# Token mixers of a two-layer trunk: top-k rounds spread over the stream, GpSimd's division and mask moved to ScalarE and VectorE

## The edit

GpSimd no longer divides by the sums of A, B and C and no longer adds B's mask. Heads 0 to 3 are multiplied by the inverse of the sum on VectorE in one instruction, heads 4 to 7 on ScalarE in four, one for each head; TensorE's transposes wait for each half by itself. VectorE adds the mask, in one instruction of all heads. The eight top-k rounds of each tile no longer run as one loop with pieces between pairs of rounds: tile 0's are placed at three points of the GA product (4, 3 and 1 rounds), tile 1's behind UQ's first piece (4), ahead of UKV's evacuation (2) and within it (2). With tile 1's rounds gone from there, the merges of YA follow B's scores directly. Some pieces are taken earlier or placed between steps. TensorE waits once for both rotary tiles ahead of TQ.

```diff
@@ GpSimd
-                for t in range(NT):
-                    normalise(l, "A", t, 8, smA[t][:, :, 0:NK[t]])
                 power((l, "lora"), cols(l, "lora"))
                 rope(l)
-                for t in range(NT):
-                    pool.wait_ge(mask_ready, at(l, "topk", t))
-                    pool.wait_ge(dve_freed[pair_banks(t)[-1][0]], at(l, "B", "scaled", t, pair_banks(t)[-1][0]))
-                    v = smB[t][:, :, 0:NK[t]]
-                    pool.tensor_tensor(v, v, score[:, t, 0:NK[t]].unsqueeze(1).to_broadcast([P, 8, NK[t]]),
-                                       ALU.add).then_inc(masked, mark(masked, l, "masked", t))
-                    pool.wait_ge(masked, at(l, "masked", t))
-                for t in range(NT):
-                    normalise(l, "B", t, 8, smB[t][:, :, 0:NK[t]])
-                for t in range(NT):
-                    normalise(l, "C", t, 8, smC[t][:, :, 0:NK[t]])
@@ ScalarE
+            def normalise(l, m, t, buf):
+                st = sstats[:, MIX[m], t]
+                act.wait_ge(inverse_ready, at(l, m, "inverse", t))
+                for hh in range(4, 8):
+                    act.activation(buf[:, hh, 0:NK[t]], buf[:, hh, 0:NK[t]], ACT.Copy, scale=st[:, 3, hh:hh + 1]).then_inc(
+                        probs_by_act, mark(probs_by_act, l, m, "P by act", t))
...
                 softmax(l, "A", 1, 8, S, smA[1], True)
+                normalise(l, "A", 0, smA[0])
                 evac(l, "PC", 0, 0, lambda b: [(tokC[:, 0, 0:336], b[:, 0:336], 1.0)])
                 relu(l, 0)
                 sp_.upto(l, "PC", 1, 2)
+                sp_.upto(l, "GA", 0, 0)
                 relu(l, 1)
-                sp_.upto(l, "GA", 0, 0)
                 evac(l, "PC", 1, 0, lambda b: [(tokC[:, 0, 336:672], b[:, 0:336], 1.0)])
+                normalise(l, "A", 1, smA[1])
...
                 sp_.upto(l, "YA", 1, 0)
+                sp_.upto(l, "GB", 0, 0)
                 take_out(l, "TK", TK(l))
-                sp_.upto(l, "GB", 0, 0)
                 softmax(l, "B", 0, 8, P, smB[0])
                 sp_.upto(l, "GB", 0, 1)
                 take_out(l, "TQ", TQ(l))
                 sp_.upto(l, "GB", 0, 2)
+                normalise(l, "B", 0, smB[0])
                 softmax(l, "B", 1, 8, S, smB[1], name="GB")
                 sp_.upto(l, "GB", 1, 0)
                 probs_out(l, "B", 0)
+                normalise(l, "B", 1, smB[1])
                 gates(l, "GB", 0)
...
-                softmax(l, "C", 0, 8, P, smC[0])
+                softmax(l, "C", 0, 8, P, smC[0], name="YB")
                 sp_.upto(l, "YB", 1, 0)
                 softmax(l, "C", 1, 8, S, smC[1], name="YB", b0=1)
+                normalise(l, "C", 0, smC[0])
                 sp_.upto(l, "GC", 1, 0)
+                normalise(l, "C", 1, smC[1])
                 probs_out(l, "C", 0)
@@ TensorE
             def turn_probs(l, m, t, buf):
-                pe.wait_ge(probs_ready, at(l, m, "P", t))
                 for i, (b, _, _) in enumerate(prob_jobs(m, NK[t])):
                     kt, g = i // 2, i % 2
+                    if i == 0:
+                        pe.wait_ge(probs_by_dve, at(l, m, "P by dve", t))
+                    if i == 1:
+                        pe.wait_ge(probs_by_act, at(l, m, "P by act", t))
...
+                pe.wait_ge(rope_step, at(l, "qrope1", "done"))
                 for i, (b, _, _) in enumerate(TQ(l)):
-                    pe.wait_ge(rope_step, at(l, f"qrope{i // 2}", "done"))
@@ VectorE
+            def normalise(l, m, t, buf):
+                inverse(l, m, t, 8, m == "A")
+                v = buf[:, 0:4, 0:NK[t]]
+                dve.wait_ge(inverse_ready, at(l, m, "inverse", t))
+                dve.tensor_tensor(v, v, sstats[:, MIX[m], t, 3, 0:4].unsqueeze(2).to_broadcast([P, 4, NK[t]]), ALU.mult).then_inc(
+                    probs_by_dve, mark(probs_by_dve, l, m, "P by dve", t))
+
+            def add_mask(l, t):
+                v = smB[t][:, :, 0:NK[t]]
+                dve.wait_ge(mask_ready, at(l, "topk", t))
+                dve.tensor_tensor(v, v, score[:, t, 0:NK[t]].unsqueeze(1).to_broadcast([P, 8, NK[t]]), ALU.add).then_inc(
+                    masked, mark(masked, l, "masked", t))
+                dve.wait_ge(masked, at(l, "masked", t))
...
-            def topk(l, t, name, b, k):
+            def topk(l, t, first, last):
                 sc = score[:, t, 0:NK[t]]
-                for r in range(TOPK // 8):
+                for r in range(first, last):
                     dve.max(top8[:, :], sc).then_inc(vector_step, mark(vector_step))
                     dve.wait_ge(vector_step, tally.total[vector_step])
                     dve.match_replace(sc, top8[:, :], sc, TAKEN).then_inc(vector_step, mark(vector_step))
                     dve.wait_ge(vector_step, tally.total[vector_step])
-                    if r % 2 == 1:
-                        sp_.toward(l, name, b, k)
...
-                inverse(l, "A", 0, 8, True)
+                normalise(l, "A", 0, smA[0])
...
                 index_scores(l, 0)
-                inverse(l, "A", 1, 8, True)
+                normalise(l, "A", 1, smA[1])
                 sp_.upto(l, "PC", 1, 2)
+                sp_.upto(l, "GA", 0, 0)
                 index_scores(l, 1)
-                sp_.upto(l, "GA", 0, 0)
                 evac(l, "PC", 1, 1, lambda b: [(tokC[:, 1, 336:672], b[:, 0:336], 1.0)])
+                topk(l, 0, 0, 4)
                 sp_.upto(l, "GA", 0, 2)
...
                 sp_.upto(l, "GA", 1, 1)
+                topk(l, 0, 4, 7)
                 weighed_low(l, "A", 1)
                 sp_.upto(l, "GA", 1, 2)
+                topk(l, 0, 7, 8)
...
                 sp_.upto(l, "UQ", 0, 0)
-                topk(l, 0, "UKV", 0, 0)
-                sp_.upto(l, "UKV", 0, 0)
+                topk(l, 1, 0, 4)
+                sp_.upto(l, "UQ", 0, 1)
                 for b in range(2):
                     evac(l, "UQ", b, 1, lambda bb: [(uq_dst(1, b), bb[:, 0:512 - 256 * b], 1.0)])
+                    sp_.upto(l, "UKV", 0, b - 1)
                 sp_.upto(l, "YA", 0, 0)
+                topk(l, 1, 4, 6)
                 for b in range(2):
                     evac(l, "UKV", b, 1, lambda bb: ukv(bb, 1, b))
+                    if b == 0:
+                        topk(l, 1, 6, 8)
...
                 scaled_scores(l, "B", 1, pair_banks(1), smB[1], biasB, HD ** -0.5)
-                topk(l, 1, "GB", 0, 0)
                 for t in range(NT):
                     merge(l, "YA", 0, t, True)
+                sp_.upto(l, "GB", 0, -1)
                 take_out(l, "TK", TK(l))
                 sp_.upto(l, "GB", 0, 0)
-                dve.wait_ge(masked, at(l, "masked", 0))
+                add_mask(l, 0)
                 masked_max(l, "B", 0, 8, P, smB[0])
...
                 sp_.upto(l, "GB", 0, 2)
-                dve.wait_ge(masked, at(l, "masked", 1))
+                add_mask(l, 1)
+                normalise(l, "B", 0, smB[0])
                 masked_max(l, "B", 1, 8, S, smB[1])
-                inverse(l, "B", 0, 8)
...
-                inverse(l, "B", 1, 8)
+                normalise(l, "B", 1, smB[1])
                 probs_out(l, "B", 0)
...
-                inverse(l, "C", 0, 8)
+                normalise(l, "C", 0, smC[0])
                 sp_.upto(l, "GC", 0, 0)
                 for t in range(NT):
                     merge(l, "YB", 1, t, False)
-                inverse(l, "C", 1, 8)
+                    sp_.upto(l, "GC", 0, 1 + t)
+                normalise(l, "C", 1, smC[1])
```

More of the change, by code:

```diff
@@ L408, in trunk @@
         probs_ready = sem("probs_ready")
+        probs_by_act = sem("probs_by_act")
+        probs_by_dve = sem("probs_by_dve")
         relu_ready = sem("relu_ready")
@@ L491, in upto @@
                 self.to(min(blocks[(l, name, b)].piece0 + k + 2, self.limit(l)))
-            def toward(self, l, name, b, k):
-                self.to(min(self.next + 1, blocks[(l, name, b)].piece0 + k + 2, self.limit(l)))
             def limit(self, l):
@@ L2131, in topk @@
                     dve.wait_ge(vector_step, tally.total[vector_step])
-                    if r % 2 == 1:
-                        sp_.toward(l, name, b, k)
-                dve.tensor_scalar(sc, sc, 0.5 * TAKEN, NEG, ALU.is_gt, ALU.mult).then_inc(
-                    mask_ready, mark(mask_ready, l, "topk", t))
+                if last == TOPK // 8:
+                    dve.tensor_scalar(sc, sc, 0.5 * TAKEN, NEG, ALU.is_gt, ALU.mult).then_inc(
+                        mask_ready, mark(mask_ready, l, "topk", t))
             for l in range(DEPTH):
```

## What the kernel has to compute

```python
h = rms_norm(x, norm_mix[layer])
(aq, ak, av, bq, bk, bv, iq, ik, iw, cq, ckv, kr, gate_logits) = jnp.split(h @ w_in[layer], split_points, axis=-1)
# A:
p = jnp.exp(s - m)
p = p / (jnp.sum(p, axis=-1, keepdims=True) + jnp.exp(sk - m))
# B, for each block of 128 queries; topk = 64 of 256 keys:
score = jnp.einsum('bqh,bqhs->bqs', iwb.astype(jnp.float32) * (IDX_HEADS ** -0.5), jax.nn.relu(logits))
score = jnp.where(key_chunk[None, None, :] <= qchunk[None, :, None], score, -jnp.inf)
_, idx = lax.top_k(score, topk)
...
p = jax.nn.softmax(s, axis=-1)
# C:
s = jnp.where(key_chunk[None, :] <= qchunk[:, None], s, NEG_INF)
p = jax.nn.softmax(s, axis=-1)
# merge:
merged = (gates[:, :, 0] * (o_a @ w_branch[layer, 0])
          + gates[:, :, 1] * (o_b @ w_branch[layer, 1])
          + gates[:, :, 2] * (o_c @ w_branch[layer, 2]))
x = x + merged @ w_out[layer]
```

## Baseline

| what | value |
| --- | --- |
| median of 3 runs | 2062.62 us (2062.03 to 2064.29) |
| the profiled execution | 2064.47 us, span 2062.7 us |
| PE busy | 1968.2 us (95%) |
| DVE busy | 1553.6 us (75%) |
| ACT busy | 1291.3 us (63%) |
| POOL busy | 110.0 us (5%) |
| mean granted TensorE clock | 0.986 |
| chain that ended last | PE 88%, DVE 4%, ACT 3%, issue 2%, DMA 2% |

### Its profile

The page is one execution under the profiler, slowest core; times in us unless marked ns, Lnnn a source line. Parts: engine busy times, 40 slices in busy tenths (PEclk is TensorE's granted clock), DMA queues, the critical chain, the costliest instruction groups (busy, mean ns, idle before and its releaser), DMA issues.

```text
span 2062.7 us, 28183 instructions
## 1 busy us (share of the span) xinstructions
PE 1968.2 (95%) x9434; PEld 1618.3 (78%) x9434; DVE 1553.6 (75%) x1753; ACT 1291.3 (63%) x1663; POOL 110.0 (5%) x98
## 2 busy tenths in 40 slices
PE   6998999999998988999889999999999999999998
PEld 5876778788887876778768888888888888888886
DVE  4776675554555776675579899898989989899897
ACT  3545654444443544654368787887778878778785
POOL 1131100000000131100000000000000000000000
PEclk9999999999999999999989999999999999999999
DMA  8342554455553342454359999999999999999994
GB/s 269 122 173 83 184 195 142 140 205 182 200 178 129 112 164 102 166 192 156 120 203 373 342 360 366 331 363 331 367 356 346 369 328 365 352 355 367 328 371 161
DMA packets 227907, 513.04 MB, mean 249 GB/s; under 512 B 8208, under 2 KB 19280, under 8 KB 227840
## 3 DMA queue, kind: packets, MB, share of 16 engines
q1 hardware_dynamic: 223584, 502.51, 68.2%
q0 software_dynamic: 2160, 7.52, 1.2%
q10 hardware_dynamic: 2096, 2.12, 0.3%
HBM read 511.05 MB, written 1.07 MB: 248 GB/s over the span
## 4 chain that ended last, share of the span: by engine, by line
PE 88%; DVE 4%; ACT 3%; issue 2%; DMA 2%; POOL 0%; SPq 0%; DVEq 0%; ACTq 0%; POOLq 0%
PE bank L824 15%; PE bank L830 15%; PE bank L825 15%; PE bank L1604 7%; PE bank L1610 7%; PE bank L1618 7%; PE bank L641 4%; PE bank L651 4%; PE bank L647 4%; PE bank L1631 2%; DVE wlo L470 2%; PE bank L776 2%; PE bank L792 2%; ACT whi L467 1%; PE bank L1653 1%
## 5 line engine op out<-in xcount | busy, mean ns | idle before, releaser
L470 DVE TENSOR_TENSOR wlo<-raw,whi 128x1024 fp32r<-128x1024 f32 (+3 forms) x958 | 1152.5, 1238 | 249.1 <-ACT whi L467 227.8
L467 ACT ACTIVATE whi<-raw 128x1024 fp32r<-128x1024 f32 (+3 forms) x958 | 995.5, 1056 | 292.8 <-PE bank L830 148.6
L824 PE MATMUL bank<-whi,xg_hi 128*128 128x512 f32 x896 | 354.5, 396 | 1.8 <-ACT whi L467 1.8
L825 PE MATMUL bank<-whi,xg_lo 128*128 128x512 f32 x896 | 349.2, 390 | 0.0
L830 PE MATMUL bank<-wlo,xg_hi 128*128 128x512 f32 x896 | 276.5, 390 | 0.0
L830 PEld LDWEIGHTS bank<-wlo,xg_hi 128*128 128x128 f32 x896 | 168.1, 188 | 36.3 <-DVE wlo L470 0.5
L824 PEld LDWEIGHTS bank<-whi,xg_hi 128*128 128x128 f32 x896 | 168.3, 188 | 36.0 <-ACT whi L467 2.6
L825 PEld LDWEIGHTS bank<-whi,xg_lo 128*128 128x128 f32 x896 | 168.4, 188 | 33.3
L1604 PE MATMUL bank<-whi,hT_hi 128*128 128x512 f32 (+3 forms) x576 | 154.4, 392 | 26.8 <-DVE merged L2081 16.8
L824 PE MATMUL bank<-whi,hidT_hi 128*128 128x512 f32 x448 | 175.1, 391 | 0.0
L825 PE MATMUL bank<-whi,hidT_lo 128*128 128x512 f32 x448 | 174.4, 389 | 0.0
(11 more groups left out here) (309 smaller groups left out, 2137.1 us busy)
## 6 DMA issues: line engine op xcount, KB each, us to landing
raw<-in_moe_w_gu SPq DMA_DIRECT2D x224, 1024.0 KB, 5.6
raw<-in_moe_w_down SPq DMA_DIRECT2D x112, 1024.0 KB, 5.6
raw<-in_w_in SPq DMA_DIRECT2D x34, 1024.0 KB, 4.9
raw<-in_ffn_w_gu SPq DMA_DIRECT2D x28, 1024.0 KB, 5.0
raw<-in_xa_wkv SPq DMA_DIRECT2D x16, 1024.0 KB, 5.1
raw<-in_ffn_w_down SPq DMA_DIRECT2D x14, 1024.0 KB, 4.8
raw<-in_w_branch SPq DMA_DIRECT2D x12, 1024.0 KB, 4.9
raw<-in_w_out SPq DMA_DIRECT2D x8, 1024.0 KB, 5.0
```

The costliest lines, as they stand in the source:

```text
L467: self.eng.activation(whi[:, ps, 0:size], src, ACT.Copy).then_inc(high_ready, mark(high_ready, "high", p))
L470: self.eng.tensor_tensor(wlo[:, ps, 0:size], src, whi[:, ps, 0:size].bitcast(F32), ALU.subtract).then_inc(low_ready, mark(low_ready, "low" ...
L824: pe.matmul(o, hi[:, k], wh, start=first and (c == 0 or outs[0] != outs[1]), stop=False)
L825: pe.matmul(o, lo[:, k], wh, start=False, stop=False)
```

## Timing with the edit

New time over old: 0.9872, so faster.

The kernel after took 2037.56 us (2035.28 to 2038.76, four runs) against 2062.57 us (2062.03 to 2064.29) for the kernel before: 25.0 us less, a ratio of 0.9872 with an interval of 0.9859 to 0.9886.

What follows compares the result with a forecast made beforehand. In the mixers TensorE was taken as the bound, losing time where VectorE comes late. Waits (33 us) and clock (10) gave 43, less 10 for new work: 33 us saved, 2030 us, range 2018 to 2046.

Steps and rivals of the forecast that it cites:

- Removed waits: Per layer, TensorE's waits for YA's first merge (8.4 us), UQ's evacuation (4.2), low parts (4.0) mostly go: 33 us in both.
- The clock: Mixer matmuls slowed by the low clock behind long waits speed up: 5 us a layer, 10 in both.
- New waits: In the mixers, VectorE's and ScalarE's added work, as around C's softmax, takes back 5 us a layer, 10 in all.
- The move off GpSimd: Without GpSimd's division beside them, VectorE's low-part subtractions in the mixers speed up: most of 4.0 us waiting a layer goes.

## Review

### Why the prediction was right in its direction and range, and where its steps missed

**The main cause.** The kernel became 25.0 us faster (2062.57 to 2037.56 us) because VectorE and ScalarE no longer held up TensorE in front of two bank handovers of each layer's mixers: TensorE's idle time in the mixers fell from 37.4 to 15.1 us. Three moves of order did it, each measured. Moving tile 0's top-k rounds from ahead of UQ's evacuation into the GA product took, by itself, 13.4 us off the kernel before, and the 4.2 us wait of each layer with it. Moving one piece of ScalarE's ahead of its take-out of C's transposed keys took 8.2 us off by itself. Taking tile 1's rounds out of the path to YA's first merge is worth 6 to 7 us in the new kernel: with them put back it took 2044.41 us and still gained 19.2 us. The whole new order with GpSimd's work left on GpSimd gained 21.2 us. The single gains sum to more than that, so they overlap in part; where is not shown.

**Removed waits: the sizes were right, one cause was half seen.** The prediction took 8.4, 4.2 and 4.0 us a layer, 33 us in both. After, the first two are gone and the third is 0.4, which is 32.4 us in both. But it put the whole 8.4 us down to tile 1's rounds. Their own time is about half: with the rounds back in the new kernel the wait was 3.3 us, and with only ScalarE's piece moved in the old kernel it fell to 4.6. Moving tile 1's rounds alone in the old kernel was not tried; it may well have ended the whole wait, as the stall lay between them. VectorE had stood still for 3.84 us between two rounds, waiting for a high part (its idle time named `ACT whi`), while ScalarE, idle for 10.41 us, waited for TensorE's transposes with that piece next in its program.

**The clock: over-sized.** The prediction added 10 us for matmuls that ran at the low clock behind the long waits, by rows in which four matmuls took 2.05 us behind a wait (granted clock 0.50) and 0.92 us later (1.00). In the mixers of both layers, from A's first score products to the last product of the output projection, the same 1972 matmuls took 7.2 us less (363.0 to 355.9). One low stretch stayed: in GA of layer 0, behind a wait of 2.89 us for a high part, four matmuls take 1.97 us, at a granted clock of 0.54.

```profile
101.23 1.97 PE L1601 MATMUL bank<-whi,hT_hi 128*128 128x512 f32 x4 [2.89 <-ACT whi L469]
```

At this place the kernel before took 1.47 us (clock 0.79), and had another slow group just ahead (1.50 us for four at 0.73, behind a wait of 2.44 us). In layer 1 there was less to win: 3.2 us, against 3.9 in layer 0, and not 5.

**New waits: right in size, put in the wrong place.** The prediction took 10 us for them in both layers. PE's idle time in the mixers fell by 22.3 us where 32.4 us of waits went, so 10.1 us came: `smC` 4.2, `qCT` 2.5, `whi` 1.6 more, the rest small. The largest lies where VectorE's mask (2.28 us) and product (0.69 us) now stand ahead of C's scores, not around C's softmax where the prediction looked; with mask and product left on GpSimd it was not there. That it came out as taken is luck, as it was not worked out from any wait.

**Outside the mixers: put at nothing.** The rest of the program took 3.3 us more in the profiled run, all of it in TensorE's busy time (1605.2 to 1608.5). Part is clock: at the start of layer 1, behind a wait of 1.86 us, the ninth to twelfth matmuls took 1.91 us for four, at a granted clock of 0.50, and 1.09 us at 1.00 before. Over the profiled runs of all eight kernels this untouched part took 1660.7 to 1665.6 us, and whether the change has a share in that is not shown.

**The move off GpSimd: the step was right as a mechanism, but its worth hangs on the order.** Beside one of GpSimd's idle products three of VectorE's subtractions took 6.53 us, against 3.12 us after. The four idle products put into each layer of the new kernel took 9.3 us of the 25.0, with TensorE's wait for low parts up from 0.4 us to 5.3 us in layer 0 and 5.6 in layer 1. Yet in the old order moving the work off GpSimd made the kernel 4.8 us slower: low parts gained 2.5 us a layer, but with the new wait for `smC` (2.1 us a layer) and smaller ones TensorE's idle time in the mixers rose by 2.3 us in all. In the new order the move is worth 4 to 5 us (21.2 against 25.0; the intervals of the two ratios overlap a little, and the idle time in the mixers, 9.4 against 7.5 us a layer, points the same way). So the step holds in the new order and not in the old, and most of the 25.0 us does not come from it.

The sum: 33 us were forecast and 25.0 measured, inside the range of 2018 to 2046 us. In the profiled spans (2062.7 to 2036.5 us) it is 32.4 us of waits removed and 7.2 for the clock, less 10.1 of new waits and 3.3 outside the mixers, 26.2 in all. The gap of some 7 us is thus 3 for the clock, 3 outside the mixers and 1 for the waits removed. Pieces placed between the exponentials of C were not tried by themselves.

Not every VectorE instruction beside GpSimd was held up: in the kernel before, a reduction over 128x1024 took 1.21 us inside GpSimd's 4.56 us mask, and 1.22 us after, with GpSimd idle. What sets it apart from the subtractions is not shown.

```profile
167.26 4.56 POOL L1261 TENSOR_TENSOR smB<-smB,score 128x2048 f32<-128x2048 f32 x1 [17.89 <-DVE score L2134]
...
169.44 1.21 DVE L2031 TENSOR_REDUCE sstats<-smB 128x8 f32<-128x1024 f32 x1
```

### What to carry to other kernels

When a wait ends at engine X, read X's own idle time inside the stretch before: here 3.84 of 8.4 us was X waiting for a third engine whose next useful step stood behind one that could not start yet, and one moved line was worth 8.2 us. Where engines run fixed programs, put steps that many wait for ahead of steps that must wait themselves, and long optional work (top-k rounds) where its engine shows idle time: tile 0's rounds cost 13.4 us in one place and no new wait of note in another. Judge a move of work between engines in the order it will run in: the same move lost 4.8 us in one order and gained 4 to 5 in the other. And compare two traces by the same work, not by the same window of time: 60 to 260 us takes in another stage once the mixers are shorter.

### What the hardware showed that was not expected

The subtraction that was held up has no idle time of VectorE ahead of it in the trace: with GpSimd's work put back, the one beside GpSimd's mask is listed with 4.60 us of its own, against 1.23 us elsewhere. VectorE's busy share (75% before, 76% after) did not show such stalls, and the mean of the subtractions of 128x1024 and less hardly did (1.24 us before, 1.22 after). They showed in the longest subtraction in the mixers of layer 0 (4.63 us before, 1.42 after) and in TensorE's wait for low parts there (4.0 us before, 0.4 after). And the collision moved with the schedule: with the new order and GpSimd's work left in place, one hit a subtraction of GB, 4.60 us against 1.22 us in the kernel after.
